# Last expert unit: the accumulator's rows added behind the second down piece, second half first

### What is the reference?

```python
def hier_moe(x, w_grp, b_grp, w_er, b_er, w_gate, w_up, w_down):
    ...
    for e in range(N_EXPERTS):
        y = (jax.nn.silu(xt @ w_gate[e]) * (xt @ w_up[e])) @ w_down[e]
        out = out + combine[:, e:e + 1] * y
    return out.reshape(b_, s, dm)
...
        x = x + hier_moe(rmsnorm(x, norm_ffn[l]), ...)
    return rmsnorm(x, norm_final)
```

### Which lines change?

In the last unit, the matmuls of the second down piece stand ahead of the wait for the gather and of the additions. The second half's additions come first and release its readers (`s_dn1`), the first half's come last and release theirs (`s_wused`). The accumulation in each bank now closes with the addition, not with the last matmul of the piece.

```diff
-            def down(j, slot, hf, half, first=True):
+            def down(j, slot, hf, half, first=True, last_piece=True):
                 bank = down_bank(hf, half)
                 for k in range(2):
 ...
                     last = split3(bank, HH[:, f, P * hf:P * hf + P], HL[:, f, P * hf:P * hf + P],
-                                  WH[:, slot, w], WLS[slot][:, w], first and f == 0, f == 3)
+                                  WH[:, slot, w], WLS[slot][:, w], first and f == 0, last_piece and f == 3)
                 return last
...
             def add_rows(hf, alone=False):
                 for half in range(2):
-                    mm(down_bank(hf, half), ident, rows_[:, hf, 512 * half:512 * half + 512],
-                       start=alone, stop=alone)
+                    last = mm(down_bank(hf, half), ident, rows_[:, hf, 512 * half:512 * half + 512],
+                              start=alone, stop=True)
+                return last
...
             down(4, 2, 0, 0)
             down(4, 2, 0, 1).then_inc(s_wused, 1)
+            pe.wait_ge(s_wlo, 6 * u + 6)
+            with pe.If(second > 0):
+                down(5, 0, 1, 0, last_piece=False)
+                down(5, 0, 1, 1, last_piece=False)
+            down(5, 0, 0, 0, last_piece=False)
+            down(5, 0, 0, 1, last_piece=False)
             pe.wait_ge(s_gath[0], 16 * n_loop + 64 - FEWER[0])
             with pe.If(second > 0):
-                add_rows(1)
+                add_rows(1).then_inc(s_dn1, 1)
             with pe.If(second < 1):
-                add_rows(1, alone=True)
-            add_rows(0)
-            pe.wait_ge(s_wlo, 6 * u + 6)
-            with pe.If(second > 0):
-                down(5, 0, 1, 0)
-                down(5, 0, 1, 1)
-            down(5, 0, 0, 0).then_inc(s_dn1, 1)
-            down(5, 0, 0, 1).then_inc(s_wused, 1)
+                add_rows(1, alone=True).then_inc(s_dn1, 1)
+            add_rows(0).then_inc(s_wused, 1)
```

### What does the profiler show before the change?

One profiled execution on the slowest core, in us unless ns is written; L12 is line 12 of the kernel. 1 busy time (PEld: TensorE's weight loads), 2 busy tenths in 40 slices (PEclk: granted clock), 3 DMA queues, 4 the chain that ended last, 5 costly groups with the idle time before them and its releaser, 6 DMA issues.

```text
span 936.8 us, 16632 instructions
## 1 busy us (share of the span) xinstructions
PE 888.7 (95%) x5168; PEld 717.6 (77%) x5169; DVE 666.5 (71%) x1166; ACT 448.1 (48%) x710; POOL 295.5 (32%) x307
## 2 busy tenths in 40 slices
PE   8999999999999989999978999999999999999974
PEld 7888788888888868888866777877887676676652
DVE  7882357576575888777687887668646888888774
ACT  7422425353343533222233667556545666676662
POOL 0300000000000001000105688475436685786463
PEclk9999999999999999999978899999999999999997
DMA  8531103011200763212646899979885999999876
GB/s 304 139 106 45 45 23 113 24 57 57 62 30 22 218 234 113 90 69 77 238 180 208 293 378 375 326 214 322 244 253 195 335 328 334 329 313 375 257 250 262
DMA packets 86201, 183.59 MB, mean 196 GB/s; under 512 B 8395, under 2 KB 29216, under 8 KB 86146
## 3 DMA queue, kind: packets, MB, share of 16 engines
q1 hardware_dynamic: 76114, 153.48, 47.2%
q0 software_dynamic: 9872, 29.32, 11.9%
q10 hardware_dynamic: 160, 0.07, 0.0%
HBM read 150.89 MB, written 31.40 MB: 195 GB/s over the span
## 4 chain that ended last, share of the span: by engine, by line
PE 75%; DVE 7%; issue 7%; DMA 3%; ACT 3%; POOL 2%; POOLq 1%; DVEq 0%; SPq 0%; ACTq 0%
PE PS L1946 20%; PE PS L1948 18%; PE PS L1947 18%; PE PS L2241 2%; PE PS L2268 2%; DMA RAW<-in_w_up_dram 1%; PE PS L2154 1%; DMA XG<-acc_dram,idxc 1%; DMA XT<-in_x_dram 1%; DVE WP L595 1%; PE PS L2079 1%; PE PS L2296 1%; PE PS L2209 1%; PE PS L2053 1%; PE PS L1953 1%
## 5 line engine op out<-in xcount | busy, mean ns | idle before, releaser
L1669 DVE TENSOR_TENSOR WL<-RAW,WH 128x2048 fp32r<-128x2048 f32 x94 | 214.2, 2289 | 54.7 <-ACT WH L1071 54.1
L1071 ACT ACTIVATE WH<-RAW 128x2048 fp32r<-128x2048 f32 x96 | 183.7, 1914 | 37.3 <-PE PS L1948 15.1
L1946 PE MATMUL PS<-WH,XH 128*128 128x512 f32 x304 | 127.5, 419 | 2.4 <-issue 1.5
L1948 PE MATMUL PS<-WH,XL 128*128 128x512 f32 x304 | 119.9, 395 | 0.0
L1947 PE MATMUL PS<-WL,XH 128*128 128x512 f32 x304 | 119.6, 393 | 0.0
L810 POOL TENSOR_TENSOR dst<-dst,stat 128x4 f32<-128x4 f32 x8 | 8.2, 1020 | 328.5 <-DVE dst L1626 328.5
L818 POOL TENSOR_TENSOR stat<-stat 128x1 f32<-128x1 f32 x107 | 74.9, 709 | 54.7 <-ACT YB L1180 28.1
L1946 PE MATMUL PS<-HNH,WP 128*128 128x512 f32 x208 | 84.9, 408 | 1.6 <-issue 1.6
L1947 PE MATMUL PS<-HNL,WP 128*128 128x512 f32 x208 | 82.6, 397 | 0.0
L1948 PE MATMUL PS<-HNH,WP 128*128 128x512 f32 x208 | 82.4, 396 | 0.0
L1946 PEld LDWEIGHTS PS<-WH,XH 128*128 128x128 f32 x304 | 57.6, 190 | 23.2 <-issue 13.3
(11 more groups left out here) (383 smaller groups left out, 1936.2 us busy)
## 6 DMA issues: line engine op xcount, KB each, us to landing
RAW<-in_w_gate_dram SPq DMA_DIRECT2D x32, 1024.0 KB
RAW<-in_w_up_dram SPq DMA_DIRECT2D x32, 1024.0 KB
RAW<-in_w_down_dram SPq DMA_DIRECT2D x32, 1024.0 KB
wraw<-in_w_in_dram SPq DMA_DIRECT2D x22, 512.0 KB, 4.2
XT<-in_x_dram SPq DMA_DIRECT2D x8, 512.0 KB, 7.2
vo_dram<-vo SPq DMA_DIRECT2D x16, 256.0 KB, 2.1
wout<-in_w_out_dram SPq DMA_DIRECT2D x4, 1024.0 KB, 6.9
VM<-vo_dram SPq DMA_DIRECT2D x16, 256.0 KB, 5.5
```

What stands on the lines that cost most here:

```text
L1071: A(WH[:, d % SPLITS, :], RAW[:, j, :], ACT.Copy).then_inc(s_whi, 1)
L1669: V.tensor_tensor(WLS[d % SPLITS][:, :], RAW[:, TURN[d][1] if d else 0, :], WH[:, d % SPLITS, :].bitcast(fp32), ALU.subtract).then_inc(s_w ...
L1946: mm(bank, ah, bh, start=start, stop=False)
L1948: return mm(bank, al, bh, start=False, stop=stop)
```

### How long did it take before?

| | |
|---|---|
| median of 3 runs | 939.72 us |
| the 3 runs | 933.68, 941.09, 939.72 us |
| the profiled execution, its time | 939.8 us |
| its span | 936.8 us |
| mean granted TensorE clock | 0.979 |
| TensorE matmuls busy | 888.7 us (95%) |
| VectorE busy | 666.5 us (71%) |
| ScalarE busy | 448.1 us (48%) |
| GpSimd busy | 295.5 us (32%) |
| share of the chain that ended last: PE | 75% |

### Did it help?

About level: a run takes 0.28% less time than it did.

The change took the median from 938.11 us (20 runs, 933.68 to 941.09) to 935.53 us (20 runs, 932.57 to 937.62). The ratio is 0.9972, 95% interval 0.9960 to 0.9985, so 2.6 us faster, between 1.4 and 3.8 us.

A forecast was written before the change was run, and what follows sets the result against it. TensorE's wait for the gathered rows was to be filled, after which the last tile's store holds the scatters. Scatter gains of 2.0 and up to 2.4 us summed to 2.2 of 936.8; forecast 937.5 us, range 932.8 to 941.2.

The forecast's parts named there:

- TensorE's part: Last unit: second down piece fills the gather wait, additions take 3.4 to 5.73 us, TensorE ends 5.4 to 7.7 us earlier.
- The level of the clock: TensorE's additions, at half clock before: 5.73 us if that stays, about 3.4 us if the clock stays at full.
- the second piece's end: TensorE, last unit: 24 matmuls of some 5.5 us run from 911.4 to about 916.9 us, just when the gather lands.
- little of it reaches the end: Scatters of the last rows wait for the last tile's store, landing at 928.95 us; 2.2 us of TensorE's gain remains.
- One term: First scatter, behind the last tile's store: moves from 931.01 to about 929.0 us, 2.0 us earlier.
- the sum: Whole kernel: first scatter 2.0 us earlier, second up to 2.4; together 2.2 us of 936.8, or 0.2%.
- The way to a slower time: Busier TensorE and earlier bank reads delay the last tile's chain or store by over 2 us: then about 941 us.

### Why was the prediction right, and which term was mis-sized?

**Main cause.** The kernel became 2.6 us faster (interval 1.4 to 3.8) because TensorE no longer stands idle for the gathered rows with a down piece behind it: its PSUM banks are complete 6.1 us earlier. It gained no more because the scatters of the last rows also wait for the stores of the eight whole output tiles, of which the last tile's lands last. With the change and the last four of these stores left out, the kernel took 933.83 us against 937.49 before (0.9947), with the second scatter coming 3.2 us sooner than with the change alone; the same stores left out of the kernel before gained nothing (1.0012, 0.9997 to 1.0026).

**TensorE's part held.** The forecast was that the second piece would fill the wait, that the additions would take 3.4 to 5.7 us and that the banks would be complete at 920.3 to 922.6 us. They took 3.60 us at full clock and the banks were complete at 920.19 (forecasts in the times of the trace before). Counted from the first load of a whole tile, which stands ahead of the changed section, that is 20.0 us against 26.1 before, so 6.1 us earlier, where the forecast had 5.4 to 7.7. The level of the clock was left open in the forecast; it was full with TensorE busy from 903.95 us on, as it also was in the old order once useless matmuls filled the wait (3.69 us). The forecast took the second piece's end for 916.9 from a first piece at full clock. That it ended at 916.75 was in part luck: counted from the first tile load it came 1.6 us later than forecast, but that load was issued 1.7 us earlier in this execution, and in the first piece the clock was granted at 0.56 and 0.59 from 905 to 909 us, where before it was 1.00. Such a fall to 0.60 or less stands in five of the eight traces, one of them with the old order. The additions needed no wait: the gather had landed by 915.5 us.

**That little of it reaches the end held.** Of TensorE's gain only about 2.2 us were forecast to reach the end, because the last tile's store would then hold the scatters; it does. The slack behind it is shown: 4.45 us of useless matmuls ahead of the additions left the ratio at 0.9975, and 8.75 us of them gave it back, 1.0020.

**One term was mis-sized.** The forecast let the first scatter start as the last store lands, at 928.95 us, a gain of 2.0 us, and put the time between landing and scatter at next to nothing. The store took its 5.7 us as forecast, but the scatter started 0.94 us behind the landing (927.6 to 928.54). The trace of the kernel before has such a time too: its second scatter starts 0.83 us behind the end of the normalization that it waits for (931.98 to 932.81):

```profile
...
930.69 1.29 DVE L1932 SCALAR_TENSOR_TENSOR XG<-PS,fin,VM 128x1024 f32<-128x1024 f32 x1 [0.66 <-POOL fin L928]
...
```

With that the first scatter gains, counted from the last tile's store, 7.76 - 6.65 = 1.1 us, and the second 10.86 - 9.31 = 1.55 us, counted from the last tile's scaling, where up to 2.4 was forecast. So the profiled executions show 1.1 to 1.6 us (from the first tile load to the end it is 34.9 less 33.7, 1.2 us), where the sum said 2.2.

**The median and the range.** The forecast of 937.5 us came out 2.0 us too high: 1.6 of it is the starting point, 939.72 us by three runs where twenty gave 938.11, and 0.4 the gain, 2.6 us timed where 2.2 were forecast. That the timed gain comes so near is in part luck, as the traces show only 1.1 to 1.6. The range of 932.8 to 941.2 us was the spread of three runs of the kernel before and would have held without any gain.

**The way to a slower time did not show.** It was that the busier TensorE delays the last tile's chain or its store by over 2 us. The last tile's scaling started 20.4 us behind the first tile load, before 20.0, and its store took 5.7 us in both.

**What is left of 2.6 us.** In the two profiles the spans differ by 2.9 us, and 1.7 of it (901.95 to 900.22) lay ahead of the first tile load, before anything that the change touches. In the six other profiles this load was issued between 896.35 and 902.08 us, so such a difference comes between executions. The 1.55 us lie inside the measured interval, the 1.2 us just below it. In the six other profiles the change of the tail and the timed difference part by up to 1.5 us, either way, so a single profile is no finer than that; whether the timed ratio holds a further microsecond that is due to the change, no run decides.

**Faster additions alone gave the same tail.** With the old order and six useless matmuls in the wait, so that the additions ran at full clock (3.69 us) and the second piece still stood behind them, the first half was squared 1.7 us earlier than before (924.75 - 900.34 = 24.4 us behind the first tile load, before 928.09 - 901.95 = 26.1), and the kernel took 936.64 us against 937.59 (0.9983, 0.9968 to 0.9999), with the same 9.3 us from the last scaling to the second scatter. In the traces 1.7 us of TensorE's gain were thus enough, and the others are slack. The times don't settle it: 1.0 us was gained (0.1 to 3.0) against 2.6 with the change (1.4 to 3.8).

### What carries over to other kernels?

When work is moved into a wait, follow the join behind it, not the engine: here two arms meet at the scatter, TensorE's rows and the last tile's store, and they were some 1.5 us apart by the second scatter, so banks complete 6.1 us earlier bought about 1.5. Put behind the late data only what needs it, and look at the granted clock behind every wait of TensorE: the additions cost 5.73 us behind an idle stretch and 3.60 us behind matmuls. To see how much of a gain is slack, put a known delay where the work was, and time one such matmul in the trace first.

### What did the runs show of the hardware?

The last store's bytes were through well before it landed. In the kernel after, by stretches of 1 us (PE, PEld, DVE, ACT, POOL busy; clock, DMA share, GB/s):

```profile
...
925.00:926.00 1.00, 0.00 (x0) 0.00 (x0) 0.87 (x1) 0.00 (x0) 0.00 (x0) 0.50 0.54 221
926.00:927.00 1.00, 0.00 (x0) 0.00 (x0) 0.00 (x0) 0.00 (x0) 0.00 (x0) 0.50 0.07 29
927.00:928.00 1.00, 0.00 (x0) 0.00 (x0) 0.00 (x0) 0.00 (x0) 0.00 (x0) 0.50 0.01 4
...
```

The DMA engines are busy to about 925.5 us, the landing shows at 927.6, and the scatter starts at 928.54: some 2 us of completion and 0.9 us on GpSimd, 3 us in which next to nothing moves. The Trainium skill, "DMA: Bandwidth & Descriptors", Anatomy of one DMA, puts about 2 us of fixed cost on a DMA issued through GpSimd, most of it the confirmation that the last byte has landed. This store was issued from SyncE's queue, and its 2.1 us from the last traffic to the landing are near that figure.

A float32 matmul of 128x512 took 0.87 us at full clock (ten in 8.75 us), in two entries of the profile, where the matmuls of the split products follow each other at 0.23 us. The four additions (eight entries) of 3.60 us thus cost as much TensorE time as 16 of those.
